# Gate products of six token blocks moved between the far pairs of the attention

## The chip, the cores and the metric

The kernel runs on the 8 cores of one Trainium2 chip. Each core does the same program on its own 16 of the 128 token chunks, every eighth one; there is no exchange between cores. A time is the device time in microseconds of the slowest core. TensorE is PE in the profile (weight loads apart as PEld), VectorE DVE, ScalarE ACT, GpSimd POOL, SyncE SP.

## What is computed

One transformer layer over 16,384 tokens of width 1024. Cut to what matters here:

```python
u = rms_norm(h, norm_mix_pre[l])
q_n, kc_n, ..., g_n, q_s, k_s, v_s, gate_a, gate_b = jnp.split(u @ w_in[l], IN_OFFSETS, axis=-1)
o_a = nsa_attention(q_n, ...)        # compressed + selected + window attention, 8 heads in 2 groups
o_b = swa_sink_attention(q_s, ...)   # sliding window of 128 with sinks
y = jax.nn.sigmoid(gate_a) * (o_a @ w_up_nsa[l]) + jax.nn.sigmoid(gate_b) * (o_b @ w_up_swa[l])
h = h + rms_norm(y @ w_out[l], norm_mix_post[l])
u = rms_norm(h, norm_mlp_pre[l])
f = jnp.square(jax.nn.relu(u @ w_mlp_in[l])) @ w_mlp_out[l]
h = h + rms_norm(f, norm_mlp_post[l])
```

`gate_a` and `gate_b` are products of u with two 1024 x 1024 parts of `w_in`. They need only u, which is known long before the attention.

## The kernel before

A core owns 16 chunks of 128 tokens. Stages A and C (to about 540 us) make keys, values, queries, the compressed keys, and store u of the own tokens in HBM (`uo_d`). Stage D is the attention, stage EF the rest.

**Stage D.** `AttnPlan` writes out the whole order. The work is cut into passes: for each chunk j and group g one over compressed keys (cmp), one over the window (win), one of the sliding window attention (swa), one over selected keys (sel). A pass is a row of pairs; a pair is two key tiles of 128 for four heads. Per pair q the loop in `pe()` writes the scores of pair q+3 (two matmuls of 512 columns into one of three buffers `psS`; near pairs and local ones add a bias by a matmul with the identity, L1141), then the values of pair q (eight matmuls of 65 columns into one of two banks `psO`, L1158). ScalarE takes one exp per pair (L1091), from `psS` into one of four `PT` buffers. The scores wait for the exp three pairs before, the values for the exp of their own pair. A sel pass of chunk j has 4j far pairs, which need no bias, and four near ones; `near_between` lays the near ones among the last far ones. The local passes of chunk j+1 come before the sel pass of chunk j.

At the end of a pass VectorE copies `psO` to one of six `OT` buffers (`NOT = 6`). While a pass accumulates in one bank of `psO`, the other is used for small work "beside" it: sums of block scores (band), transposes of selection masks (trb) and of outputs (fin). The plan puts these and VectorE's other work (norm, pick, fcopy) behind a pair by readiness, bank and an account of VectorE's time (`fits`, `place`, `force`); late ones are forced, a norm when its `OT` buffer is about to be needed. SP loads queries and the local tiles of chunk j+2 (`misc_load`, into buffers of two, `KWj[p]` and so on) when the sel pass of chunk j begins, in the order of the pairs, and waits in order. POOL casts the weights of stage EF from f32 to bf16 in HBM, one transfer of 256 KB per 12 pairs (`casts`), the gate weights first. In the last sel passes SP loads the gate weights (`Wg`) and the others into the SBUF of the keys.

**Stage EF, blocks.** The 2048 own tokens are done in eight blocks (`NE`) of 256 (`EB`). A gate unit n = 8 eb + fc is 128 features of both gates for one block: 16 matmuls of 256 columns into `pG` (L1445), then a sigmoid by ScalarE into one of 16 slots `G` (L1564). `LEAD = 12` units go first; then, for every fc, the up product (eight matmuls, L1457) is followed by the gate unit 12 ahead. VectorE multiplies and adds (L1668, L1672) into `yT`; the up product of n waits for the product of n-2. After eight of them comes z (64 matmuls, L1470), which waits for the sums; ScalarE copies and squares it, a statistics product follows at fc = 1 of the next block (L1479), and VectorE adds the residual in four parts at fc 3 to 6 (L1681, L1685). SP loads o of the next block when the last up product is done (L1378), x, u, and stores h. After the last z comes the MLP with weights loaded meanwhile by POOL.

Of the kernel before, what the change touches and what calls it, by code (L numbers as in the profile page):

```python
# [20 lines left out]
EB = 256  # L21
NOT = 6
# [40 lines left out]
class Pair:  # L63
# [3 lines left out]
    def __init__(self, ps, pi):  # L67
        self.ps, self.pi = ps, pi
        self.width = ps.width(pi)
        self.far = ps.kind == "sel" and 2 * pi < 8 * ps.j  # L70
        self.then = []
# [20 lines left out]
class AttnPlan:  # L92


    def __init__(self):
        self.ch = [Chunk(j) for j in range(NOWN)]
        self.by, self.passes, self.pairs, self.quarter_free = {}, [], [], []
        local = {(k, g): [self.run("cmp", k, g, self.ch[k].nct), self.run("win", k, g, 5), self.run("swa", k, g, 2)]
                 for k in range(NOWN) for g in range(2)}
        first = [local[0, 0], local[0, 1]]  # L100
        self.pairs += first[0][0] + first[1][0] + first[0][1] + first[0][2] + first[1][1] + first[1][2]
        for j in range(NOWN):
            for g in range(2):
                sel = self.run("sel", j, g, self.ch[j].nkt)
                self.pairs += sum(local.get((j + 1, g), []), [])
                self.pairs += near_between(sel[0:4 * j], sel[4 * j:])
        for q, pair in enumerate(self.pairs):
            ps = pair.ps
            pair.start = ps.p0 is None
            if pair.start:  # L110
                ps.p0, ps.last, ps.no = q, q + ps.npair - 1, len(self.passes)
                self.passes.append(ps)
            pair.stop = ps.last == q
        for c in range(4):
            last = self.by["sel", NOWN - 1, 1]
            self.quarter_free.append(max(q for q, pair in enumerate(self.pairs) if pair.ps is last and pair.pi // 16 == c))
        self.order_work()
# [6 lines left out]
    def order_work(self):  # L124
# [3 lines left out]
        now = dve = free = 0.0  # L128
        self.band_of, self.trb_of, self.fin_of = {}, {}, {}
# [94 lines left out]
        for q, pair in enumerate(self.pairs):  # L224
# [20 lines left out]
            while todo:  # L245
                can = [w for w in todo if (ready(w) if end else fits(w))]
                can += [w for w in todo if end and not can and w.kind == "fin"]
                if not can:
                    break
                place(min(can, key=urgency))  # L250
            late = self.passes[ps.no - NOT + 1] if pair.stop and ps.no >= NOT - 1 else None
# [12 lines left out]
        assert not todo  # L264
# [9 lines left out]
def build():  # L274
# [43 lines left out]
    wg_d = scratch("wg_d", [128, 8, 2, 1024])  # L318
# [29 lines left out]
    with root:  # L348
# [8 lines left out]
        Wg = KTf[:, 0:S].rearrange("p (k a n) -> p k a n", k=8, a=2)  # L357
# [563 lines left out]
        def stage_d():  # L921
# [3 lines left out]
            QS = [sbD(f"QS{p}", [128, 2, 512], BF16) for p in range(2)]  # L925
            KWj = [sbD(f"KWj{p}", [128, 2, 640], BF16) for p in range(2)]
            VWj = [sbD(f"VWj{p}", [128, 5 * 130], BF16) for p in range(2)]
            K2j = [sbD(f"K2j{p}", [128, 2, 256], BF16) for p in range(2)]
            V2j = [sbD(f"V2j{p}", [128, 2 * 130], BF16) for p in range(2)]
# [22 lines left out]
            win_in, swa_in, at_in = ([sem(f"{n}{p}_in") for p in range(2)] for n in ("win", "swa", "at"))  # L952
# [15 lines left out]
            casts = [(wg_d.ap()[:, kc, a, :], row(w_g[a], kc), wg_cast) for kc in range(8) for a in range(2)]  # L968
# [6 lines left out]
            def kw_load(eng, j):  # L975
                eng.dma_start(out=KWj[j % 2][0:64], in_=ko_d.ap()[:, j, 0:640].rearrange("(g d) n -> d g n", g=2)).then_inc(win_in[j % 2], 16)


            pads = [(kind, j, g) for j in range(2) for g in range(2) for kind in ("cmp", "win", "swa")]

            def pool():
# [7 lines left out]
                for n, (dst, src, cast_done) in enumerate(casts):  # L989
                    POOL.wait_ge(o_done, 12 * n + 12)  # L990
                    POOL.dma_start(out=dst, in_=src).then_inc(cast_done, 16)

            def sp():
# [5 lines left out]
                def vw_load(j):  # L999
                    SP.dma_start(out=VWj[j % 2][:], in_=vo_d.ap()[:, j, 0:650]).then_inc(win_in[j % 2], 16)  # L1000

                def swa_load(j):
                    p = j % 2
                    SP.dma_start(out=K2j[p][0:64], in_=ko_d.ap()[:, j, 640:896].rearrange("(g d) n -> d g n", g=2)).then_inc(swa_in[p], 16)
                    SP.dma_start(out=QS[p][0:64].rearrange("p g (r q) -> p (g r) q", r=4),
                                 in_=qs_d.ap().rearrange("(r d) t -> d r t", d=64)[:, :, 128 * j:128 * j + 128]).then_inc(swa_in[p], 16)
                    SP.dma_start(out=V2j[p][:], in_=vo_d.ap()[:, j, 650:910]).then_inc(swa_in[p], 16)

                def at_load(j):
                    SP.dma_start(out=atj[j % 2][:], in_=atab_in.ap()[:, j, :]).then_inc(at_in[j % 2], 16)  # L1010

# [21 lines left out]
                for pair in plan.pairs:  # L1033
                    ps = pair.ps
                    if pair.start and ps.kind == "sel" and ps.g == 0 and ps.j + 2 < NOWN:
                        misc_load(ps.j + 2)
                    if ps is plan.by["sel", NOWN - 1, 1]:
# [6 lines left out]
                    for w in pair.then:  # L1044
                        if w.kind == "fin":
# [5 lines left out]
                    if pair.stop and ps is plan.by["sel", NOWN - 1, 0]:  # L1051
                        SP.wait_ge(wg_cast, 16 * 16)
                        SP.wait_ge(s_done, ps.last + 1)
                        SP.dma_start(out=KTf[:, 0:S], in_=wg_d.ap().rearrange("p k a n -> p (k a n)")).then_inc(wg_in, 16)
                        SP.dma_start(out=uE0, in_=uo_d.ap()[:, 0:2]).then_inc(uE0_in, 16)
# [4 lines left out]
                SP.wait_ge(uE0_in, 16)  # L1060

# [35 lines left out]
            def pe():  # L1097
                def scores(q):
# [3 lines left out]
                    if pair.start and j < 2 and ps.kind != "sel":  # L1102
                        PE.wait_ge(pad_zero, 2 + pads.index((ps.kind, j, g)))
                    if pair.start:
# [3 lines left out]
                        elif ps.kind == "swa":  # L1108
                            PE.wait_ge(swa_in[p], 48 * (j // 2 + 1))
                            PE.wait_ge(ba_in, 16)  # L1110
                        else:
# [3 lines left out]
                            if ps.kind == "win":  # L1115
                                PE.wait_ge(win_in[p], 32 * (j // 2 + 1))
                    if q >= 3:
                        PE.wait_ge(exp_done, q - 2)
                    for h2 in range(pair.width):
# [11 lines left out]
                        elif ps.kind == "win":  # L1131
                            lhsT, rhs = KWj[p][0:126, g, ks], QA[p][g][0:126, 0, :]
                            biased = True
                            bias = BW[:, g, :] if i == 0 else BS[:, i + 3, g, :]
                        else:
                            lhsT, rhs = K2j[p][0:126, g, ks], QS[p][0:126, g, :]
# [7 lines left out]
                def values(q):  # L1144
# [9 lines left out]
                    for h2 in range(pair.width):  # L1154
                        e = ((2 * pair.pi + h2) * 2 + g) * 65
                        v = {"sel": VAf, "cmp": VCf, "win": VWj[p], "swa": V2j[p]}[ps.kind][:, e:e + 65]
# [10 lines left out]
                for q, pair in enumerate(plan.pairs):  # L1167
# [3 lines left out]
                    for w in pair.then:  # L1171
# [25 lines left out]
                        elif w.kind == "fin":  # L1197
# [4 lines left out]
                            mm.then_inc(m_full, 1)  # L1202

            def dve():
                for kind, j, g in pads:
                    if kind == "swa":
                        DVE.memset(K2j[j][64:126, g, :], 0.0)
                        DVE.memset(QS[j][64:126, g, :], 0.0).then_inc(pad_zero, 1)
                    elif kind == "win":
                        DVE.memset(KWj[j][64:126, g, :], 0.0).then_inc(pad_zero, 1)  # L1210
# [66 lines left out]
                for pair in plan.pairs:  # L1277
# [4 lines left out]
                    for w in pair.then:  # L1282
# [6 lines left out]
                        elif w.kind == "trb":  # L1289
# [7 lines left out]
                            DVE.wait_ge(m_free, w.no + 1)  # L1297
                        elif w.kind == "fcopy":
# [20 lines left out]
        def stage_ef():  # L1319
# [21 lines left out]
            LEAD, NG = 12, 8 * NE  # L1341
# [10 lines left out]
            uE_in = [uE0_in, uE1_in]  # L1352
            gate_mm, gated, up_mm, t_done, y_done = sem("e_gate_mm"), sem("e_gated"), sem("e_up_mm"), sem("e_t"), sem("e_y")
# [14 lines left out]
            def sp():  # L1368
                def u_load(eb):
                    if eb >= 2:  # L1370
                        SP.wait_ge(gate_mm, 8 * (eb - 1))
                    SP.dma_start(out=uE[eb % 2][:], in_=uo_d.ap()[:, 2 * eb:2 * eb + 2]).then_inc(uE_in[eb % 2], 16)

# [27 lines left out]
                u_load(1)  # L1401
                o_load(0)
                x_load(0)
                for eb in range(NE):
                    if eb + 2 < NE:
                        u_load(eb + 2)
                    if eb + 1 < NE:
                        o_load(eb + 1)
                    if eb:
# [15 lines left out]
            def pool():  # L1425
# [5 lines left out]
                POOL.wait_ge(gate_mm, 8 * NE)  # L1431
# [4 lines left out]
            def pe():  # L1436
                def gate(n):
                    eb, fc = n // 8, n % 8
                    if fc == 0:
                        PE.wait_ge(uE_in[eb % 2], 16 * (eb // 2 + 1))  # L1440
                    if n >= 2:
                        PE.wait_ge(gated, n - 1)
                    for a in range(2):
                        for kc in range(8):
                            mm = PE.matmul(pG[n % 2][:, a, :], Wg[:, kc, a, fc * 128:(fc + 1) * 128], uE[eb % 2][:, :, kc, :],  # L1445
# [113 lines left out]
            def act():  # L1559
                def sigmoid(n):  # L1560
                    ACT.wait_ge(gate_mm, n + 1)
# [286 lines left out]
```

## Time and profile before

| | us |
|---|---|
| median of 3 runs | 2503.98 |
| range of the runs | 2502.28 to 2615.6 |
| profiled execution | 2504.97 |
| its span (slowest core, core 1) | 2503.4 |
| spans of the eight cores | 2490.1 to 2503.4 |
| mean granted TensorE clock by core | 0.983 to 0.988 |

The profiled execution is 1.6 us longer than its span. The page divides the span into engines' busy time, 40 slices and the chain that ended last. Of that chain 88% is TensorE. The attention fills the slices in which ScalarE is at nine tenths or more; the blocks of stage EF lie between 1766 and 2031 us, the MLP behind them. A busy TensorE is not TensorE at its peak, since matmuls overlap: the start times of a timeline tell what one really holds.

### The profile page before, as it was taken

The numbers are of one execution on the slowest core, as the hardware profiler recorded it, in microseconds if no ns is written. First come the engines' busy times: TensorE is split into PE (matmuls) and PEld (weight loads), VectorE is DVE, ScalarE is ACT, GpSimd is POOL, SyncE is SP. The second block draws the span as 40 slices with busy tenths as digits, with TensorE's granted clock in tenths as the row PEclk, the third lists the DMA queues.
The fourth block names the chain that finished last, engine by engine and source line by source line (L and its number), as shares of the span: only waits on it lengthen the run. The fifth ranks groups of instructions, "written<-read, shape, count | busy, mean of one in ns | idle before, by whom it ended". The sixth has DMA issues, their size and how long they took to land.

```text
span 2503.4 us, 63766 instructions; the slowest of 8 cores (2490.1 to 2503.4 us)
## 1 busy us (share of the span) xinstructions
PE 2354.6 (94%) x23856; PEld 1596.4 (64%) x23856; DVE 897.1 (36%) x2191; ACT 1634.1 (65%) x1892; POOL 138.0 (6%) x247
## 2 busy tenths in 40 slices
PE   6999999887999999999999999999899989999998
PEld 3555554434556655555555555555788778888887
DVE  4777774135644322221221212100144542222222
ACT  4455451136999999999999999999333433223332
POOL 1000002610000000000000000000000000000000
PEclk9999999989999999999999999999999989999999
DMA  8779987932333222322222222103345541111100
GB/s 227 256 252 279 267 252 184 189 58 42 62 57 53 49 44 34 50 46 31 48 45 31 44 32 37 23 10 127 88 146 160 184 144 52 35 35 35 35 18 35
DMA packets 166037, 237.56 MB, mean 95 GB/s; under 512 B 63824, under 2 KB 137680, under 8 KB 155216
## 3 DMA queue, kind: packets, MB, share of 16 engines
q1 hardware_dynamic: 134672, 173.66, 23.4%
q0 software_dynamic: 30928, 59.66, 14.0%
q8 instruction: 204, 3.34, 0.6%
q14 instruction: 89, 0.73, 0.1%
q10 hardware_dynamic: 144, 0.16, 0.0%
HBM read 222.78 MB, written 73.20 MB: 118 GB/s over the span
## 4 chain that ended last, share of the span: by engine, by line
PE 88%; issue 4%; DMA 3%; DVE 3%; ACT 1%; POOL 1%; SPq 0%; DVEq 0%; ACTq 0%; POOLq 0%
PE psS L1139 25%; PE psO L1158 12%; PE pG L1531 6%; PE pZ L1554 4%; PE pU L1554 4%; PE p_v L702 4%; PE pG L1445 4%; PE psS L1141 4%; PE pU L1531 3%; PE p_kcn L673 2%; PE p_st L653 2%; PE p_vcn L673 2%; PE p_ks L673 2%; PE pU L1457 2%; PE pZ L1470 2%
## 5 line engine op out<-in xcount | busy, mean ns | idle before, releaser
L1091 ACT ACTIVATE PT<-psS 128x1024 bf16<-128x1024 f32 x912 | 931.5, 1238 | 20.8 <-PE psS L1141 11.4
L1139 PE MATMUL psS<-QA,KT 127*128 127x512 bf16 (+1 forms) x2176 | 669.6, 379 | 52.2 <-DVE QA L1295 5.8
L1158 PEld LDWEIGHTS psO<-VAf,PT 128*128 128x128 bf16 x6528 | 306.8, 97 | 196.3 <-issue 8.6
L1091 ACT ACTIVATE band<-psS 128x1024 bf16<-128x1024 f32 (+1 forms) x304 | 379.8, 1249 | 12.3 <-PE psS L1141 7.9
L1158 PE MATMUL psO<-VAf,PT 128*128 128x65 bf16 x6528 | 331.8, 193 | 0.9 <-ACT PT L1091 0.5
L1281 DVE COPY OT<-psO 128x260 f32<-128x260 f32 x128 | 54.6, 429 | 652.0 <-PE psO L1158 649.8
L1139 PEld LDWEIGHTS psS<-QA,KT 127*128 127x128 bf16 (+1 forms) x2176 | 148.4, 97 | 125.7 <-issue 108.5
L600 DVE SCALAR_TENSOR_TENSOR uTw<-xq,gn,rs 128x512 bf16<-128x512 f32 x256 | 172.4, 747 | 103.3 <-ACT rs L565 103.3
L1720 DVE TENSOR_TENSOR GH<-yT 128x512 bf16<-128x512 bf16 x128 | 54.3, 424 | 317.2 <-ACT yT L1636 317.2
L1531 PE MATMUL pG<-u,W1m 128*128 128x256 bf16 x1376 | 158.5, 273 | 0.0
L556 ACT ACTIVATE WQ<-xq 128x2048 bf16<-128x2048 f32 x64 | 120.8, 1910 | 46.0 <-DMA xq<-xb 46.0
L1141 PE MATMUL psS<-uTw,ident 128*128 128x512 bf16 x384 | 149.3, 389 | 0.0
L1531 PEld LDWEIGHTS pG<-u,W1m 128*128 128x128 bf16 x1376 | 134.6, 98 | 15.6
L1158 PEld LDWEIGHTS psO<-VAf,band 128*128 128x128 bf16 x2176 | 102.6, 97 | 65.8 <-issue 1.8
L563 ACT ACTIVATE rs<-p_st,epst 128x512 f32<-128x512 f32 x32 | 22.0, 687 | 145.0 <-PE p_st L653 145.0
L1554 PE MATMUL pZ<-GH,KT 128*128 128x256 bf16 x1024 | 114.4, 273 | 0.0
L1554 PE MATMUL pU<-GH,KT 128*128 128x256 bf16 x1024 | 114.4, 273 | 0.0
L702 PE MATMUL p_v<-WV,uTw 128*128 128x128 bf16 (+3 forms) x1024 | 111.5, 267 | 0.0
L1158 PE MATMUL psO<-VAf,band 128*128 128x65 bf16 x2176 | 110.8, 193 | 0.5 <-ACT band L1091 0.5
L1554 PEld LDWEIGHTS pU<-GH,KT 128*128 128x128 bf16 x1024 | 100.2, 98 | 11.6
L1554 PEld LDWEIGHTS pZ<-GH,KT 128*128 128x128 bf16 x1024 | 100.2, 98 | 11.6
L1636 ACT ACTIVATE yT<-pG 128x512 bf16<-128x512 f32 x86 | 51.3, 596 | 84.6 <-PE pG L1531 81.3
(228 smaller groups left out, 3065.6 us busy)
## 6 DMA issues: line engine op xcount, KB each, us to landing
xq<-xb SPq DMA_DIRECT2D x64, 1024.0 KB, 7.1
w_d<-w_m POOLq DMA_DIRECT2D x64, 256.0 KB, 4.4
xoE<-xT_own SPq DMA_DIRECT2D x8, 1024.0 KB, 6.5
W1m<-w_d POOLq DMA_DIRECT2D x8, 1024.0 KB, 6.3
ht_d<-xoE SPq DMA_DIRECT2D x8, 1024.0 KB, 7.2
KT<-w_d POOLq DMA_DIRECT2D x2, 4096.0 KB, 15.4
QA<-qn_d SPq DMA_DIRECT2D x88, 64.0 KB, 3.7
xoE<-ht_d SPq DMA_DIRECT2D x5, 1024.0 KB, 5.8
```

The lines of the kernel that those rows point to most:

```text
L556: ACT.activation(sq[:, 4 * h:4 * h + 4, :], xt[s][:, 4 * h:4 * h + 4, :], AF.Square).then_inc(squared, 1)
L600: DVE.scalar_tensor_tensor(uT[s][:, :, kc, :], xt[s][:, kc, :].rearrange("p (t n) -> p t n", t=4), gn[:, 0, kc:kc + 1], rs[s][:].rearrange ...
L673: mm = PE.matmul(pp[:], WK[:, kc, 128 * i:128 * i + 128], u[:, :, kc, :], start=(kc == 0), stop=(kc == 7))
L702: mm = PE.matmul(pv, u[:, t4, kc, :], WV[:, kc, 0:w], start=(kc == 0), stop=(kc == 7))
L1091: ACT.activation(probs(q), psS[q % 3][:, 0:pair.width, :].rearrange("p a c -> p (a c)"), AF.Exp).then_inc(exp_done, 1)
L1139: mm = PE.matmul(psS[q % 3][:, h2, :], lhsT, rhs, start=True, stop=not biased)
L1141: mm = PE.matmul(psS[q % 3][:, h2, :], ident[:], bias, start=False, stop=True)
L1158: mm = PE.matmul(psO[ps.no % 2][:, 65 * h:65 * h + 65], pr[:, h2 * 512 + 128 * h:h2 * 512 + 128 * h + 128], v, start=(pair.start and h2 == ...
L1281: DVE.tensor_copy(OT[ps.no % NOT][:].rearrange("p h e -> p (h e)"), psO[ps.no % 2][:, 0:260]).then_inc(evacuated, 1)
L1445: mm = PE.matmul(pG[n % 2][:, a, :], Wg[:, kc, a, fc * 128:(fc + 1) * 128], uE[eb % 2][:, :, kc, :], start=(kc == 0), stop=(kc == 7))
L1531: mm = PE.matmul(pH[n % 3][:, b, :], W1m[:, kc, hc * 128:(hc + 1) * 128], u2[:, kc, :], start=(kc == 0), stop=(kc == 7))
L1554: mm = PE.matmul(pF[m % 2][:, b, :], W2m[m // 2][:, hc, c0:c0 + 128], hid[:, hc, :], start=(hc == 0), stop=(hc == 31))
```

## The change

The gate products of blocks 0 to 5 (`EA = 6`, 48 units) are done in stage D between far pairs of the sel passes of chunks 4 and up, up to three matmuls behind a pair, into the bank beside the pass. The plan starts a unit when no band, pick, trb, fcopy or fin is open, the bank is free, at least eight pairs of the pass are left and the pairs q+3 to q+7 are far; while a unit is open, no band, trb or fin is placed. VectorE copies the finished unit as it is (raw, no sigmoid) to bf16, SP stores it in `gr_d`. The weights come in tiles of 256 KB (three buffers), u in pieces of two chunks (one buffer); `wg_d` is laid out by tiles, so a cast writes runs of 128 elements. To make room, local tiles have one buffer in place of two and `OT` four in place of six; the loads of the local tiles of chunk j+2 move from the sel pass of group 0 to that of group 1 and wait for the swa pass of chunk j+1. The first passes are reordered: both cmp passes of chunk 1, sel of chunk 0 group 0, the win and swa passes of chunk 1, sel of chunk 0 group 1. The 16 casts of the gate weights come one per 4 pairs.

In stage EF no unit goes ahead on TensorE; `LEAD` is 8. For the first 48 units SP loads the raw products into the slots of `G`, four units at a time (512 KB), and the sigmoid works in place. Blocks 6 and 7 have their gate units as before, beside the up products of blocks 5 and 6.

```diff
-NOT = 6
+NOT = 4
+EA = 6
@@ AttnPlan.__init__
+        second = [local.pop((1, 0)), local.pop((1, 1))]
+        self.pairs += second[0][0] + second[1][0] + self.run("sel", 0, 0, self.ch[0].nkt)
+        self.pairs += second[0][1] + second[0][2] + second[1][1] + second[1][2] + self.run("sel", 0, 1, self.ch[0].nkt)
-        for j in range(NOWN):
+        for j in range(1, NOWN):
@@ order_work
             if w.kind in ("band", "trb", "fin"):
+                if unit:
+                    return False
...
+            if steady and ps.kind == "sel" and not unit and self.units < 8 * EA and q >= again_at:
+                quiet = not any(w.kind in ("band", "pick", "trb", "fcopy", "fin") for w in todo)
+                if (quiet and free <= now and evac[ps.no - 1] <= now and ps.last - q >= 8 and
+                        all(p.far for p in self.pairs[q + 3:q + 8])):
+                    unit = Work("gate", j=self.units)
...
+            if unit:
+                pair.gates = [(unit,) + ak for ak in unit.left[0:3]]
+                unit.left = unit.left[3:]
+                if not unit.left:
+                    pair.then.append(unit)
+                    dve = free = max(dve, now + 0.6) + 0.8
+                    again_at = q + (6 if self.units % 8 == 0 else 1)
+                    unit = None
@@ stage_d, casts and POOL
-            casts = [(wg_d.ap()[:, kc, a, :], row(w_g[a], kc), wg_cast) for kc in range(8) for a in range(2)]
+            casts = [(wg_d.ap()[:, :, a, kc, :], row(w_g[a], kc).rearrange("p (f n) -> p f n", n=128), wg_cast) for kc in range(8) for a in range(2)]
...
-                    POOL.wait_ge(o_done, 12 * n + 12)
+                    POOL.wait_ge(o_done, 4 * n + 4 if n < 16 else 12 * n + 12)
@@ stage_d, SP
                     if j >= 2:
                         SP.wait_ge(mtok_done, 2 * (j - 2) + 2)
-                        SP.wait_ge(o_done, plan.by["swa", j - 2, 1].last + 1)
+                    SP.wait_ge(o_done, plan.by["swa", j - 1, 1].last + 1)
...
-                    if pair.start and ps.kind == "sel" and ps.g == 0 and ps.j + 2 < NOWN:
+                    if pair.start and ps.kind == "sel" and ps.g == 1 and ps.j + 2 < NOWN:
                         misc_load(ps.j + 2)
+                    if pair.start and ps is plan.by["sel", 4, 0]:
+                        SP.wait_ge(wg_cast, 16 * 16)
+                        u_load(0)
+                        for t in range(3):
+                            w_load(t)
+                    for unit, a, kc in pair.gates:
+                        t = 2 * unit.j + a
+                        if kc == 7:
...
+                            if a == 1 and unit.j % 8 == 7 and unit.j // 8 + 1 < EA:
+                                u_load(unit.j // 8 + 1)
+                            if t + 3 < 16 * EA:
+                                w_load(t + 3)
...
+                        if w.kind == "gate":
+                            SP.wait_ge(m_free, w.no + 1)
+                            SP.dma_start(out=gr_d.ap()[:, w.j].rearrange("p a n -> p (a n)"), in_=gst).then_inc(gst_out, 16)
@@ stage_d, PE (behind values(q) and the works of the pair) and DVE
+                        mm = PE.matmul(beside(unit)[:, EB * a:EB * a + EB], WgT[t % 3][:, kc, :], uG[:, :, kc, :],
+                                       start=(a == kc == 0), stop=(a == 1 and kc == 7))
...
+                        elif w.kind == "gate":
+                            DVE.wait_ge(m_full, w.no + 1)
+                            if w.j:
+                                DVE.wait_ge(gst_out, 16 * w.j)
+                            DVE.tensor_copy(gst, beside(w)[:]).then_inc(m_free, 1)
@@ stage_ef
-            LEAD, NG = 12, 8 * NE
+            LEAD, NG, NU = 8, 8 * NE, 8 * EA
...
+                def raw_load(h):
+                    if 4 * h < NU:
+                        if h >= 4:
+                            SP.wait_ge(t_done, 4 * h - 12)
+                        SP.dma_start(out=G[:, 4 * (h % 4):4 * (h % 4) + 4], in_=gr_d.ap()[:, 4 * h:4 * h + 4]).then_inc(raw_in[h % 4], 16)
...
-                for n in range(LEAD):
-                    gate(n)
...
                         up(eb, fc)
-                        if 8 * eb + fc + LEAD < NG:
+                        if NU <= 8 * eb + fc + LEAD < NG:
                             gate(8 * eb + fc + LEAD)
...
+                    if n < NU:
+                        ACT.wait_ge(raw_in[n // 4 % 4], 16 * (n // 16 + 1))
+                        ACT.activation(G[:, n % 16], G[:, n % 16], AF.Sigmoid).then_inc(gated, 1)
+                        return
```

## Rows read from the trace of the kernel before

**Rows 1.** Page, busy us (share of the span) and instructions by engine.
```profile
PE 2354.6 (94%) x23856; PEld 1596.4 (64%) x23856; DVE 897.1 (36%) x2191; ACT 1634.1 (65%) x1892; POOL 138.0 (6%) x247
```
**Rows 2.** Windows: us, PE, PEld, DVE, ACT, POOL busy, PEclk, DMA share, GB/s.
```profile
560.00:600.00 40.00, 30.09 (x265) 15.73 (x264) 20.29 (x76) 21.05 (x23) 0.54 (x1) 0.84 0.15 29
...
1200.00:1300.00 100.00, 94.63 (x1215) 58.41 (x1212) 23.16 (x68) 99.47 (x111) 5.21 (x10) 1.00 0.27 41
...
1760.00:1780.00 20.00, 14.73 (x111) 12.01 (x112) 1.80 (x5) 4.76 (x7) 0.00 (x0) 0.74 0.46 128
```
**Rows 3.** Timeline of PE in far pairs: start, length, instruction.
```profile
1651.03 0.59 PE L1139 MATMUL psS<-QA,KT 127*128 127x512 bf16 x2
1651.46 0.41 PE L1158 MATMUL psO<-VAf,band 128*128 128x65 bf16 x8
1651.95 0.59 PE L1139 MATMUL psS<-QA,KT 127*128 127x512 bf16 x2
```
**Rows 4.** Lines by shape, 1610 to 1700 us: count, busy us, mean ns, idle before.
```profile
L1158 PE MATMUL psO<-VAf,PT 128*128 128x65 bf16 x584 | 29.6, 193 | 0.0
```
**Rows 5.** Windows by block (end of z to end of z), then block 7's z.
```profile
1817.60:1851.60 34.00, 30.63 (x267) 26.64 (x265) 14.51 (x28) 12.54 (x17) 0.53 (x1) 0.95 0.44 132
1851.60:1880.40 28.80, 28.80 (x266) 25.82 (x264) 14.52 (x28) 12.54 (x17) 0.53 (x1) 1.00 0.48 147
...
1909.20:1943.20 34.00, 30.56 (x266) 26.35 (x265) 14.61 (x28) 12.54 (x17) 0.53 (x1) 0.95 0.58 175
1943.20:1972.90 29.70, 29.70 (x274) 26.62 (x273) 14.61 (x28) 15.00 (x20) 0.53 (x1) 1.00 0.43 142
1972.90:2003.10 30.20, 25.42 (x203) 20.71 (x202) 17.68 (x36) 10.14 (x13) 0.53 (x1) 0.89 0.64 213
2003.10:2030.80 27.70, 20.77 (x139) 15.01 (x137) 14.34 (x28) 6.47 (x8) 0.00 (x0) 0.75 0.35 110
...
2017.90:2030.80 12.90, 10.45 (x65) 7.55 (x64) 3.86 (x8) 1.79 (x3) 0.00 (x0) 0.64 0.38 119
```
**Rows 6.** Chain that ended last, around blocks 0 and 1: start, length, what.
```profile
1766.45 23.44 PE pG L1445 x192
1789.89 0.87 PE pU L1457 x8
1790.76 1.75 PE pG L1445 x16
...
1809.76 11.11 DMA oE<-obt_d
...
1844.87 6.99 PE pZ L1470 x64
```
**Rows 7.** Timeline of DVE in block 7.
```profile
2004.45 0.69 DVE L1668 TENSOR_TENSOR tE<-pU,GH 128x512 f32<-128x512 f32 x1 [6.14 <-PE pU L1457]
...
2005.66 0.68 DVE L1668 TENSOR_TENSOR tE<-pU,GH 128x512 f32<-128x512 f32 x1
...
2009.97 0.69 DVE L1668 TENSOR_TENSOR tE<-pU,GH 128x512 f32<-128x512 f32 x1
...
2012.70 0.68 DVE L1668 TENSOR_TENSOR tE<-pU,GH 128x512 f32<-128x512 f32 x1
```
**Rows 8.** Timeline of PE in block 7; idle before and its releaser in brackets.
```profile
2006.33 1.03 PE L1479 MATMUL pSt<-zsq,ones 128*128 128x256 bf16 x8 [1.25 <-ACT zsq L1583]
...
2017.90 1.96 PE L1470 MATMUL pZ<-yT,KT 128*128 128x256 bf16 x7
2022.22 8.81 PE L1470 MATMUL pZ<-yT,KT 128*128 128x256 bf16 x57 [2.35 <-DVE yT L1672]
```
**Rows 9.** Tile oE (256 KB a load), its loads' time to landing.
```profile
DMA to landing us min/median/max: 3.0/5.4/11.1
```
**Rows 10.** Lines by shape, 1610 to 1700 us, a copy from psO.
```profile
L1308 DVE COPY oTs<-psO 128x512 bf16<-128x512 bf16 x2 | 0.8, 424 | 3.0 <-PE psO L1201 3.0
```
**Rows 11.** Waits of ACT, 538 to 640 us: total, times, longest.
```profile
ACT PT L1091 <- PE psS L1141: 10.3, 11, 4.2
```

More of the change, by code:

```diff
@@ L70, in __init__ @@
         self.far = ps.kind == "sel" and 2 * pi < 8 * ps.j
-        self.then = []
+        self.then, self.gates = [], []
 class Work:
@@ L128, in order_work @@
         now = dve = free = 0.0
+        unit, self.units, again_at = None, 0, 0
         self.band_of, self.trb_of, self.fin_of = {}, {}, {}
@@ L250, in order_work @@
                 place(min(can, key=urgency))
+            if steady and ps.kind == "sel" and not unit and self.units < 8 * EA and q >= again_at:
[3 more added lines that the diff above has]
+                    unit = Work("gate", j=self.units)
+                    unit.no, unit.beside, unit.left, nm = nm, ps, [(a, kc) for a in range(2) for kc in range(8)], nm + 1
+                    if ps.no + 1 < len(self.passes):
+                        self.passes[ps.no + 1].works_before = nm
+                    self.units += 1
+            if unit:
[6 more added lines that the diff above has]
+                    unit = None
             late = self.passes[ps.no - NOT + 1] if pair.stop and ps.no >= NOT - 1 else None
@@ L263, in order_work @@
                     force("trb", ahead.ps.j, ahead.ps.g)
-        assert not todo
+        assert not todo and not unit and self.units == 8 * EA, self.units
         for ps in self.passes:
@@ L317, in build @@
     uo_d = scratch("uo_d", [128, 16, 8, 128])
[L318 removed]
+    wg_d = scratch("wg_d", [128, 8, 2, 8, 128])
+    gr_d = scratch("gr_d", [128, 8 * EA, 2, EB])
     wuo_d = scratch("wuo_d", [128, 16, 1024])
@@ L924, in stage_d @@
             QA = [[QA00 if p == g == 0 else sbD(f"QA{p}{g}", [128, 5, 512], BF16) for g in range(2)] for p in range(2)]
[L925 to L929, printed above, removed]
+            QS = sbD("QS", [128, 2, 512], BF16)
+            KWj, K2j = sbD("KWj", [128, 2, 640], BF16), sbD("K2j", [128, 2, 256], BF16)
+            VWj, V2j = sbD("VWj", [128, 5 * 130], BF16), sbD("V2j", [128, 2 * 130], BF16)
+            uG = sbD("uG", [128, 2, 8, 128], BF16)
+            WgT = [sbD(f"WgT{i}", [128, 8, 128], BF16) for i in range(3)]
+            gst = band[:, 2:4, :].rearrange("p i n -> p (i n)")
             atj = [sbD(f"atj{p}", [128, 310], BF16) for p in range(2)]
@@ L951, in stage_d @@
             esink_done = sem("esink_done")
-            win_in, swa_in, at_in = ([sem(f"{n}{p}_in") for p in range(2)] for n in ("win", "swa", "at"))
+            win_in, swa_in, at_in = sem("win_in"), sem("swa_in"), [sem(f"at{p}_in") for p in range(2)]
+            ug_in, wgt_in, tile_mm, gst_out = sem("ug_in"), [sem(f"wgt{i}_in") for i in range(3)], sem("gate_tile_mm"), sem("gst_out")
             qa_in = [[qa00_in if p == g == 0 else sem(f"qa{p}{g}_in") for g in range(2)] for p in range(2)]
@@ L975, in kw_load @@
             def kw_load(eng, j):
-                eng.dma_start(out=KWj[j % 2][0:64], in_=ko_d.ap()[:, j, 0:640].rearrange("(g d) n -> d g n", g=2)).then_inc(win_in[j % 2], 16)
-            pads = [(kind, j, g) for j in range(2) for g in range(2) for kind in ("cmp", "win", "swa")]
+                eng.dma_start(out=KWj[0:64], in_=ko_d.ap()[:, j, 0:640].rearrange("(g d) n -> d g n", g=2)).then_inc(win_in, 16)
+            pads = [(kind, j, g) for j in range(2) for g in range(2) for kind in ("cmp", "win", "swa") if j == 0 or kind == "cmp"]
             def pool():
@@ L1101, in scores @@
                     p, g, j = ps.j % 2, ps.g, ps.j
-                    if pair.start and j < 2 and ps.kind != "sel":
+                    if pair.start and (ps.kind, j, g) in pads:
                         PE.wait_ge(pad_zero, 2 + pads.index((ps.kind, j, g)))
@@ L1202, in pe @@
                             mm.then_inc(m_full, 1)
+                    for unit, a, kc in pair.gates:
+                        t = 2 * unit.j + a
+                        if kc == 0:
+                            PE.wait_ge(wgt_in[t % 3], 16 * (t // 3 + 1))
+                        if a == kc == 0:
+                            PE.wait_ge(evacuated, unit.beside.no)
+                            PE.wait_ge(m_free, unit.no)
+                            PE.wait_ge(ug_in, 16 * (unit.j // 8 + 1))
+                        mm = PE.matmul(beside(unit)[:, EB * a:EB * a + EB], WgT[t % 3][:, kc, :], uG[:, :, kc, :],
+                                       start=(a == kc == 0), stop=(a == 1 and kc == 7))
+                        if kc == 7 and a == 0:
+                            mm.then_inc(tile_mm, 1)
+                        if kc == 7 and a == 1:
+                            mm.then_inc(m_full, 1)
             def dve():
@@ L1352, in stage_ef @@
             uE_in = [uE0_in, uE1_in]
+            raw_in = [sem(f"e_raw{i}_in") for i in range(4)]
             gate_mm, gated, up_mm, t_done, y_done = sem("e_gate_mm"), sem("e_gated"), sem("e_up_mm"), sem("e_t"), sem("e_y")
```

66 lines of the change are left out of this document (40 added, 26 removed).

## The prediction

> **What bounds the kernel now.** I read the tenths of the page first, then busy time by stretch, then single instructions of a far pair, then the block stage by its chain and timeline. The page gives TensorE 94% of the span and ScalarE 65% [rows 1]; that is an average over stages with different limits, and the change moves work between two of them.
>
> The attention runs from about 540 to 1757 us. In a steady 100 us there ScalarE is busy 99.47 us with 111 instructions, TensorE 94.63 us [rows 2]. ScalarE has no room: one exp of a 128x1024 pair per 0.90 to 0.92 us is the pace. TensorE's 95% has to be taken apart, because its matmuls overlap: in a far pair two score matmuls start at 1651.03, the eight value matmuls at 1651.46, the next scores at 1651.95 [rows 3]. A pair takes 0.92 us. The scores hold the array 0.43 us. The eight value matmuls are busy 0.41 us together but 193 ns each [rows 3, 4], so they start (0.41 - 0.193)/7 = 0.031 us apart and hold it 0.25 us. That is 0.68 us of work in 0.92 us; the other 0.24 us TensorE waits for an exp.
>
> The block stage (mixing and gates, up to the MLP at 2030.8) is another world. Its blocks are shown from the end of one z product to the next [rows 5]. In block 2, and in block 3 that repeats it, TensorE is busy all of 28.8 us at full clock; blocks 1 and 4 take 34.0 us with transfers late. Blocks 6 and 7 are what matters here: the second half of 6 and all of 7 have no gate products left to do, since these run 12 units ahead. Block 7 so lacks 14 us of TensorE work (8 units of 1.75 us [rows 6]) and still takes 27.7 us.
>
> **What block 7 says.** This is the row on which I build most, because blocks 1 to 4 of the changed kernel do what block 7 does now. Two things take the place of the gates. First VectorE: a gated sum alone comes every 1.2 us (2004.45 to 2005.66), one with a quarter of the residual behind it every 2.7 us (2009.97 to 2012.70) [rows 7]; TensorE needs 0.87 us for the up product, waits for the squares before the statistics (1.25 us), then for VectorE, and the z product starts 14.8 us after the block did [rows 5, 8]. Second the clock: with those waits the granted clock is 0.75 over the block and 0.64 over its z product, which takes 12.9 us [rows 5]; it waits 2.35 us for the last sums and runs partly at the lower of the two levels, 1.2 GHz, against 6.99 us in a fed block [rows 6]. The Trainium skill, TensorE: Matmul & The Clock Gate, section "HAM oscillation", says that a loop of matmul bursts with waits between them keeps falling back to the half clock, and that the product has to be kept fed; it speaks against taking filler work out of a stage. Block 7 agrees (0.75); by that rule the four blocks give 15 us, without it 38 us, and the latter is a rival below.
>
> **The change, part by part.**
>
> *Gate products into the attention.* 48 units (six blocks of eight), 16 matmuls each, 768 in all, at 0.109 us (1.75 us for 16 [rows 6]): 83.9 us of TensorE, three matmuls per far pair. A gate pair then costs TensorE 0.68 + 0.33 = 1.01 us against ScalarE's 0.92. The unit of six pairs (3, 3, 3, 3, 3, 1) falls 5 x 0.09 = 0.45 us behind, gets 0.13 us back in the last pair, and 0.24 us in each pair without gates; the planner holds the bank 1.4 us past a unit, two such pairs, before the next. What hides it: scores are written three pairs ahead, so when exp q ends, two more pairs lie ready, 1.83 us of ScalarE work, and the next scores need about 0.7 us of that. A lateness up to 1.1 us costs nothing; 0.45 is inside. Lower bound 0, upper bound all 84 us if the pace of these pairs is TensorE's after all. Busy time of TensorE leaves only 5.4 us in 100 [rows 2]; 48 units of eight pairs last 353 us, so by that row alone 19 us would be free and 65 us added. The Trainium skill, Trainium Kernel Development and Optimization, "Reading a trace", holds matmul busy time to be a bad measure because matmuls are pipelined and points to the weight loads; the trace agrees (58 us of weight loads in 100 where matmuls show 95). I take +2 us, since the start times in [rows 3] are nearer to "hidden" than the busy share is.
>
> *Weight tiles, u, raw stores.* 96 loads of 256 KB, six of 512 KB, 48 stores of 256 KB on SP's queue. A tile is asked for when the tile three before it is done, two tiles and a pause (about 8 pairs, 7.3 us) before use. The nearest loads of 256 KB, the o loads in the more crowded block stage, land in 3.0 to 11.1 us, 5.4 at the median [rows 9]; the DMA share in the attention is 0.27 [rows 2]. Hidden, unless SP is held: it runs in order and waits there for the copy of each unit, for local tiles and for the end of passes. u is asked for once per eight units, with six pairs (5.5 us) of pause. VectorE copies each unit (128x512 from PSUM: 0.69 us where a product is taken with it, 0.42 us for a bf16 copy [rows 7, 10]), 48 x 0.69 = 33 us more on an engine that is busy 23 us in 100 [rows 2]. Cost 0.
>
> *Local tiles in one buffer, four OT buffers, first chunks reordered, casts of the gate weights three times as often and in 256-byte pieces.* All of this bites at the opening. There ScalarE waits for VectorE's chain of selection: busy 21.05 of 40 us at 560 to 600, longest wait for biased scores 4.2 us [rows 2, 11]. With one buffer the loads for chunk 2 are issued when chunk 1's last local pair is done and used about five pairs (4.6 us) later, with 3 to 5.4 us to land [rows 9]. With four OT buffers a normalization is forced two passes sooner, ahead of bands and picks on VectorE. Bounds: -4 us (the second chunk's compressed scores, which start that chain, come earlier) to +8 us (two waits of the 4.2 us kind). I take +3. From chunk 4 on passes are long enough for all of it: 0.
>
> *Block stage.* Block 0: now 12 units of gates (23.4 us) come first, and the block ends at 1817.6 [rows 5, 6]. After: first raw gates and o rows must land (about 5.5 us after 1766.4, by [rows 9]), the clock is partly at its lower level after the boundary (0.74 in [rows 2]), so four up products take about 1.75 us and four 1.2 us by VectorE (no residual yet): 11.8 us, then z between 7 and 12.9, say 10: end near 1794, -24 us. Blocks 1 to 4: 125.6 us now, 4 x 27.7 = 110.8 as block 7, plus 3 us for an o load late once, as 11.11 us in [rows 6] was: -12 us. Block 5: all its eight units of gates remain beside it, 29.7 to 29.7. Block 6 has eight instead of four: 30.2 to about 29, -1 us. Block 7 as before. MLP: unchanged, and its weights are still asked for a block ahead.
>
> Sum: +2 +3 -24 -12 -1 = -32 us, against the profiled execution (2504.97 us, span 2503.4): 2473. It lies 1 us from the median of the runs shown (2503.98), which I ignore: **2472 us**.
>
> **Rivals.**
> *The block stage keeps its full clock* (speaks for it: at the start of block 7 the ups do run at full speed; against: 0.75 there). A block is then 14.8 + 6.99 + 0.2 = 22 us, 4 x 5.7 = 23 us less, and 4 us less in block 0: 2445.
> *The block stage is bound by transfers.* Raw gates add 1 MB per block where 0.5 MB of u goes, in less time; at 132 to 175 GB/s now [rows 5], with o loads as the wait of two blocks. If the blocks stay at their present mean of 31.4 us: +12 to +15 on my sum, 2487.
> *The attention pays* (the other side). The place is the far pair with gates: when a tile is late, or the pair's pace is TensorE's, ScalarE runs dry once lateness passes 1.1 us, of which the unit itself uses 0.45. Each further 0.65 us per unit costs 48 x 0.65 = 31 us and eats the gain; that is where it decides. By the busy row (65 for my 2) it is 2535, if nothing is hidden 2554. For it: SP's queue is long and in order. Against: the 0.24 us wait in every pair.
> *The change saves nothing because VectorE paces the blocks as much as the gates did* is the near end of the second rival; block 0's 24 us stay in any case.
>
> **Chances.** Forecast (2455 to 2487) 0.54; full clock (2440 to 2454) 0.18; transfers (2487 to 2502) 0.15; attention pays (2502 and above) 0.13, a third of it put beyond 2554, where opening and blocks miss too. Two per cent, 50 us, is about what a measurement of this kernel can tell from no change: faster by more 0.19, within 0.77, slower by more 0.04. The range 2443 to 2506 leaves out the far ends of the first and last rival.
>
> **What would show it.** ScalarE still busy 99 us in 100 with 111 instructions in the far passes, and the attention ending within 5 us of 1757. First z product done near 1794 (before: 1817.6), blocks 1 to 4 near 27 to 28 us with a granted clock of 0.7 to 0.9. Wrong if ScalarE waits for scores in far pairs, if SP's queue shows weight tiles landing after use, or if blocks 1 to 4 take 22 us.

## The result, and the profile after

The changed kernel takes 2481.58 us in the median of 4 runs, the kernel before 2503.77: a ratio of 0.9912, 95% interval 0.9894 to 0.993, so 22 us less (18 to 27). Each kernel had one run in a slower state of the chip (2615.6 and 2612.24 us), and the ratio is of the others. The forecast was 32 us less, 2472. The profiled execution after took 2483.35 us, its slowest core, core 0, 2481.8. The stages ahead of the attention, which the change doesn't touch, end between 532 and 545 us from core to core and run to run; so all that follows compares stages, as medians over the eight cores of a profiled execution, cut at the start times of exps and matmuls that the written-out order assigns to passes.

| us, median of eight cores | before | after |
|---|---|---|
| opening: first exp to chunk 4's first sel pass | 161.9 | 168.5 |
| from there to chunk 8's first pass (no gates yet) | 157.8 | 157.8 |
| from there to chunk 15's first sel pass (38 units) | 780.2 | 782.0 |
| chunk 15, sel of group 0 (5 units) | 58.7 | 58.3 |
| chunk 15, sel of group 1 (5 units) | 57.8 | 65.1 |
| last exp to the end of block 0's z | 62.1 | 37.1 |
| blocks 1, 2, 3, 4 | 30.0, 28.8, 28.8, 31.6 | 27.1, 27.3, 27.4, 27.3 |
| blocks 5, 6, 7 | 29.7, 30.5, 26.9 | 29.7, 28.8, 26.6 |
| MLP to the end | 472.5 | 472.5 |

The attention grew from 1216.3 to 1232.4 us, the way from its last exp to the MLP shrank from 268.7 to 231.3. The windows of core 0 after (columns as in [rows 2]): a steady stretch of the attention, then blocks 2, 4 and 7, from end of z to end of z.

```profile
1200.00:1300.00 100.00, 97.26 (x1298) 63.13 (x1296) 26.77 (x74) 99.49 (x112) 4.63 (x9) 1.00 0.36 72
...
1842.60:1869.10 26.50, 18.83 (x138) 14.12 (x136) 14.32 (x28) 12.02 (x17) 0.53 (x1) 0.87 0.57 179
...
1896.70:1924.10 27.40, 18.47 (x139) 14.06 (x137) 14.31 (x28) 12.02 (x17) 0.53 (x1) 0.88 0.68 206
...
1982.60:2009.10 26.50, 18.87 (x138) 14.19 (x136) 14.41 (x28) 6.47 (x8) 0.00 (x0) 0.87 0.70 245
```

ScalarE is as full as in [rows 2], 99.49 us and 112 instructions in 100 us, though TensorE did 64 gate products there (four units, 7.0 us at 109 ns). The blocks without gates (2 and 4) look like block 7 of [rows 5], not like a fed block less 14 us: 138 or 139 matmuls instead of 266, and only 2.3 and 1.4 us less time (median of the cores 1.5 us), with a granted clock of 0.87 and 0.88.

The timeline of TensorE after, in far pairs that carry gates (as [rows 3] before):

```profile
1714.56 0.60 PE L1192 MATMUL psS<-QA,KT 127*128 127x512 bf16 x2
1714.99 0.41 PE L1211 MATMUL psO<-VAf,PT 128*128 128x65 bf16 x8
1715.24 0.49 PE L1264 MATMUL psO<-uG,WgT 128*128 128x256 bf16 x3
1715.57 0.60 PE L1192 MATMUL psS<-QA,KT 127*128 127x512 bf16 x2
```

From scores to scores 1.01 us, without a wait. The same view eight us later, in the last sel pass:

```profile
1722.77 0.38 PE L1264 MATMUL psO<-uG,WgT 128*128 128x256 bf16 x2
1729.36 0.37 PE L1264 MATMUL psO<-uG,WgT 128*128 128x256 bf16 x1 [6.21 <-DMA WgT<-wg_d]
1729.52 1.06 PE L1192 MATMUL psS<-QA,KT 127*128 127x512 bf16 x2
```

A weight tile is 6.21 us late, and the next scores take 1.06 us in place of 0.60, at the lower clock after the pause (granted clock 0.50 from 1729.3 to 1732.8 us). The tile's own view after, the last line of it being its loads' time to landing:

```profile
L1043 SPq DMA_DIRECT2D WgT<-wg_d x96: 319/320/498, 709.3 to 1744.3; - x96
...
  DMA WgT<-wg_d: 6.2, 1
...
DMA to landing us min/median/max: 2.5/2.8/12.5
```

Of 96 loads the median lands in 2.8 us and the slowest in 12.5. SP had put the 4 MB of the gate weights for the blocks (16.8 us to landing) in its queue at 1710.43 us, when the scores of the sel pass of group 0 were done; the next three tiles, from 1716.71 us on, took 12.5, 10.2 and 7.6 us, and the first of them is the one that TensorE waits for. On the other seven cores the slowest tile took 9.4 to 12.1 us. And the opening: ScalarE's waits from 545 to 714 us (total, times, longest):

```profile
ACT PC L1144 <- PE psO L1238: 16.5, 2, 8.5
ACT PT L1144 <- PE psS L1194: 8.0, 11, 2.7
```

L1238 are the block scores (band): the exp of a cmp pass (tile PC) writes into a buffer that the band of the chunk before still reads. The kernel before has this wait too, but shorter (its core 1, 538 to 701 us):

```profile
ACT PC L1091 <- PE psO L1185: 4.7, 2, 2.4
```

There the wait for biased scores was 10.9 us in that stretch (10.3 in the shorter one of [rows 11]); it fell to 8.0, while the wait for the band rose from 5.7 (4.7 and 1.0 at two lines) to 16.5.

### The profile page after: what moved, and what is told of

The parts are those of the page before. It is cut to its first block, busy times and chain, and to the rows that moved or that the text cites. A ratio compares the mean times of both kernels' runs of the same rounds, so it can differ in the third digit from the quotient of the medians.

```text
span 2481.8 us, 64408 instructions; the slowest of 8 cores (2467.7 to 2481.8 us)
## 1 busy us (share of the span) xinstructions
PE 2311.0 (93%) x23856; PEld 1573.7 (63%) x23856; DVE 925.6 (37%) x2233; ACT 1633.2 (66%) x1892; POOL 140.0 (6%) x247
## 4 chain that ended last, share of the span: by engine, by line
PE 84%; DVE 5%; DMA 5%; issue 3%; ACT 1%; POOL 1%; SPq 0%; DVEq 0%; ACTq 0%; POOLq 0%
PE psS L1192 24%; PE psO L1211 12%; PE pG L1613 6%; PE pZ L1636 5%; PE pU L1636 5%; PE psS L1194 4%; PE p_v L727 4%; PE psO L1264 3%; PE pU L1613 3%; PE pZ L1554 3%; DMA xq<-xb 2%; PE p_st L678 2%; PE p_ks L698 2%; PE p_vcn L698 2%; PE p_kcn L698 2%
## 5 line engine op out<-in xcount | busy, mean ns | idle before, releaser
L1144 ACT ACTIVATE PT<-psS 128x1024 bf16<-128x1024 f32 x912 | 911.6, 1169 | 26.7 <-PE psS L1192 14.8
L1144 ACT ACTIVATE band<-psS 128x1024 bf16<-128x1024 f32 (+1 forms) x304 | 358.6, 1179 | 9.5 <-PE psS L1192 4.2
L1192 PEld LDWEIGHTS psS<-QA,KT 127*128 127x128 bf16 (+1 forms) x2176 | 168.2, 98 | 71.3 <-issue 46.9
L1369 DVE CAST band<-psO 128x512 bf16<-128x512 f32 x48 | 33.2, 691 | 292.7 <-PE psO L1264 292.7
L1264 PE MATMUL psO<-uG,WgT 128*128 128x256 bf16 x768 | 131.6, 273 | 6.3 <-DMA WgT<-wg_d 6.2
```

What stands on the lines that cost most here:

```text
L1144: ACT.activation(probs(q), psS[q % 3][:, 0:pair.width, :].rearrange("p a c -> p (a c)"), AF.Exp).then_inc(exp_done, 1)
L1192: mm = PE.matmul(psS[q % 3][:, h2, :], lhsT, rhs, start=True, stop=not biased)
L1264: mm = PE.matmul(beside(unit)[:, EB * a:EB * a + EB], WgT[t % 3][:, kc, :], uG[:, :, kc, :], start=(a == kc == 0), stop=(a == 1 and kc == 7))
```

## Experiments

**1. Is it the 4 MB load?** In the last sel passes:

```diff
                             if t + 3 < 16 * EA:
                                 w_load(t + 3)
+                            if t + 3 == 16 * EA - 1:
+                                SP.wait_ge(s_done, plan.by["sel", NOWN - 1, 0].last + 1)
+                                SP.dma_start(out=KTf[:, 0:S], in_=wg_d.ap()...
+                                SP.dma_start(out=uE0, ...
...
-                    if pair.stop and ps is plan.by["sel", NOWN - 1, 0]:
-                        SP.wait_ge(wg_cast, 16 * 16)
-                        SP.wait_ge(s_done, ps.last + 1)
-                        SP.dma_start(out=KTf[:, 0:S], in_=wg_d.ap()...
-                        SP.dma_start(out=uE0, ...
```

> The changed kernel, with the 4 MB load of the gate weights (and its u) put behind the last weight tile on SP's queue; before it stood ahead of the last sel pass, where five units of gates still run. Theory: the last pass takes 66 us because a weight tile landed behind that load; it falls to 58 to 59 us, the attention (first to last exp) from 1232 to about 1224.5 us, the whole from 2480 to about 2473. If the load then lands late for the blocks, up to 5 us come back there. Rival: the pass is slow because TensorE falls behind with the gate products; it stays at 65 to 66 us.

The last pass took 58.0 us and the attention 1224.5; the time was 2473.13. Tile WgT of that run:

```profile
  issue: 0.4, 1
  DMA uG<-uo_d: 0.3, 1
...
DMA to landing us min/median/max: 2.5/2.9/5.8
```

On this core, core 0, TensorE waits for no tile any more, and the slowest lands in 5.8 us (7.1 on any core). The way from the last exp to the MLP stayed (232.2). So the 7 us are the load's, and TensorE's lateness in the five units of this pass costs next to nothing (58.0 us here, 57.8 in the kernel before).

**2. What are a block's gates worth?** `EA = 6` became `EA = 4`.

> The changed kernel with 32 units (four blocks) in the attention in place of 48. Theory: the units end before chunk 15's sel passes, so the attention is 8 us shorter (1224), and blocks 3 and 4, which get their gates back, go from 27.3 to about 28.8 us each since TensorE runs at its full clock with them: net -5 us, about 2475. Rival: a block's gates are worth their TensorE time, 14 us; then blocks 3 and 4 take about 41 us and the whole is 20 us longer.

Attention 1224.1, blocks 3 and 4 28.8 us each (27.4 and 27.3 in the changed kernel), 2477.77 in all. Putting 14 us of TensorE work back into a block makes it 1.5 us longer. Two blocks' gates are therefore worth 3 us, and the last ones cost 7 where they were put, behind the 4 MB. The 2477.77 us of one execution lie inside the range of the changed kernel (2477.64 to 2483.35), so the whole shows no difference; the stages do.

**3. VectorE or the clock?** `filler(fc, n)` issues n matmuls of 256 columns into a bank of `pG` that nobody reads. In blocks 1 to 4 and 7:

```diff
                         up(eb, fc)
+                        if 1 <= eb < EA - 1 or eb == NE - 1:
...
+                            if fc == 1:
+                                filler(fc, 8)
+                            if fc in (4, 5, 6, 7):
+                                filler(fc, 16)
```

> The changed kernel with matmuls that nobody reads (operands at hand, into a free bank) in blocks 1 to 4 and 7: 8 after the second up product, 16 after each of the last four, 72 a block, 7.9 us of TensorE at full clock. Theory: these blocks lose their time to the lower clock, so with TensorE kept busy the z product goes from 12 to 13 us to about 7 us and a block from 27.3 to 22.5 to 24 us; five blocks give 17 to 22 us, about 2460. Rival: VectorE alone paces them; the blocks stay at 27 us or grow by up to 7 us each.

2471.6 us, a smaller gain than expected; the blocks took 24.9 us each, on every core but for block 1 (25.5). TensorE's timeline in block 2 of the changed kernel, around its z product, then the same of the run with fillers (its block 2 begins at 1832.46):

```profile
1842.69 1.91 PE L1541 MATMUL pU<-oE,KT 128*128 128x256 bf16 x16
...
1861.37 8.05 PE L1554 MATMUL pZ<-yT,KT 128*128 128x256 bf16 x57 [2.34 <-DVE yT L1758]
```

```profile
1849.09 0.93 PE L1554 MATMUL pZ<-yT,KT 128*128 128x256 bf16 x7
1851.15 6.38 PE L1554 MATMUL pZ<-yT,KT 128*128 128x256 bf16 x57 [1.13 <-DVE yT L1770]
1857.37 0.82 PE L1541 MATMUL pU<-oE,KT 128*128 128x256 bf16 x6
```

```profile
1832.46:1857.37 24.91, 23.18 (x210) 20.12 (x208) 14.33 (x28) 12.03 (x17) 0.53 (x1) 1.00 0.60 194
```

Both theories hold a part. The eighth matmul of z waits for VectorE's last sum, and that comes 18.7 us after the block's start in both kernels (1861.37 - 1842.69, 1851.15 - 1832.46), and so in blocks 2 and 7 of all eight cores of both runs: fillers don't move it. (VectorE is busy 14.3 of the 18.7 us; before its first and its third product it waits for TensorE.) Behind that sum the 57 remaining matmuls take 8.05 us at a mixed clock, 6.38 at the full one (window: 1.00). A block without gates is VectorE's 18.7 us plus 6.2; the lower clock adds 1.6 to 2.4 us to that.

**4. The opening.** Four kernels; first the new order of the chunks alone, in the kernel before:

> The kernel before with the new order of the first chunks alone (two buffers of local tiles, six OT buffers, casts and blocks as before). First exp to the start of chunk 4's first sel pass is 162.8 us in the kernel before and 168.4 in the changed one. Theory: the order costs it, since the cmp passes of chunk 1 come early and their exps wait for the block scores of chunk 0 to leave the shared buffer: 167 to 169 us, the whole +4 to +6. Rival: the single buffers or the early normalizations cost it: 162 to 164 us, the whole unchanged.

165.5 us, half of the loss, between what theory and rival said. ScalarE's waits in it, 540 to 706 us:

```profile
ACT PT L1094 <- PE psS L1144: 17.8, 20, 5.0
ACT PC L1094 <- PE psO L1188: 8.8, 2, 8.6
```

The 8.6 us wait for the band comes with the order alone. Then four OT buffers alone, in the kernel before:

> The kernel before with four OT buffers in place of six and nothing else. First exp to chunk 4's first sel pass is 161.9 us before, 165.5 with the new order alone, 168.5 in the changed kernel; 3 us are unexplained. Theory: the normalizations forced two passes sooner stand ahead of the selection chain on VectorE: 164 to 166 us. Rival: the single buffers of the local tiles or the denser casts cost them; then 161 to 163 us.

168.0 us: more than expected. Here no single wait grows much; the waits that the kernel before has too are each somewhat longer (541 to 704 us):

```profile
ACT PT L1091 <- PE psS L1141: 12.3, 13, 5.0
ACT PC L1091 <- PE psO L1185: 7.2, 2, 3.8
...
ACT PT L1091 <- PE psS L1139: 6.9, 6, 4.0
```

In the kernel before (538 to 701 us) they are 10.9, 4.7 and 4.1 us.

The order with single buffers of the local tiles (`[sbD(...)] * 2`, loads behind the swa pass):

> The kernel before with the new order of the first chunks and with one buffer for the local tiles (six OT buffers, casts per 12 pairs, blocks as before). The order alone gives an opening of 165.5 us, the whole set of the change 168.5. Theory: the loads into single buffers are hidden behind the pairs between, 165 to 166.5 us. Rival: they are the rest of the opening's loss; 168 to 169 us.

165.9 us, 0.4 more than without: at the median the single buffers are hidden. But the cores differ more (164.3 to 169.5 us, against 165.2 to 166.3 with the order alone), so on some of them the buffers may cost something. The casts at one per 12 pairs in the changed kernel:

> The changed kernel with one cast per 12 pairs throughout, as before; the first u and weight tiles are asked for at chunk 6's first sel pass in place of chunk 4's (the first unit runs in chunk 7). Theory (the casts in 256-byte pieces crowd the opening's loads): opening 168.5 to 165 or 166 us. Rival: the casts cost nothing; 168 to 169 us.

165.9 us, 2.6 less: the denser casts are part of it. (The first weight tiles are asked for at chunk 6 here, which is after the opening.) Another order:

> The changed kernel with another order of chunk 1's local passes: only cmp of group 0 ahead of chunk 0's first sel pass, cmp of group 1 behind it, so that its exp waits less for chunk 0's block scores (8.5 us in one wait now). Theory (the order alone costs 3.6 us): 165 to 166 us. Rival: VectorE's chain of selections bounds the opening whatever the order; the wait moves to the mask of the sel pass and it stays at 168 to 169 us.

173.1 us, outside of what theory and rival said; its longest waits are 8.8 us for the band and 5.8 us for biased scores. The band's total fell from 16.5 to 12.0 us, but the waits of the exps for biased scores (into PT and band, as the view names the tiles) rose from 11.0 to 21.1: moving one wait made the next one longer.

**5. Six OT buffers again.** `NOT = 6`, and two weight tiles to make room.

> The changed kernel with six OT buffers again; the room comes from two weight tiles in place of three. Theory: the four OT buffers cost most of the opening (six to four alone cost 6.1 us in the kernel before), so it falls from 168.5 to about 165.5 us, what the new order alone gives; two tiles are enough, since one lands 2.8 us after its issue and is used 5 pairs (4.9 us) later: stretches of chunks 8 to 15 stay at 782 us. Rival: the single buffers of the local tiles bound the opening; it stays at 168 to 169 us.

The run took 2488.08 us. Its opening took 166.7 us, so the buffers give back 1.8 of 6.6 us, not 3 (from core to core 163.7 to 168.6). But two tiles are too few, against what I expected: the stretch from chunk 8's first pass took 788.0 us (782.0 with three), the last pass 68.5. TensorE's waits from 900 to 1700 us show it:

```profile
PE psO L1264 <- DMA WgT<-wg_d: 4.1, 5, 1.8
```

**6. Versions that beat both.**

> Both gains together: the 4 MB load behind the last weight tile, and the matmuls that nobody reads in blocks 1 to 4 and 7. Theory: the two are independent (one in the last sel pass, 7 us; one in the blocks, 12 us: 24.9 in place of 27.3 us a block), so about 2480 - 19 = 2461 us, 0.983 of the kernel before, with the attention at 1224.5 us and the blocks at 24.9. Rival: the load now lands when the blocks start and collides with the raw loads there; then block 0 or 1 is 4 to 8 us longer and less than 14 us are left.

2463.24 us, 0.9841 of the kernel before (0.9819 to 0.9863). Attention 1224.9, blocks 2 to 4 at 24.9, and from the last exp to the MLP 220.9 us (219.5 with the fillers alone): the two gains are independent within 1.4 us.

> The 4 MB load behind the last weight tile, the matmuls that nobody reads in blocks 1 to 4 and 7, six OT buffers with two weight tiles, and one cast per 12 pairs. Theory: opening 163 to 165.5 us in place of 168.1, the rest as in the run with the first two: about 2459 us, 0.982 of the kernel before. Rival: the parts of the opening are not additive, as VectorE's chain bounds it; 2462 to 2464 us as without them.

Opening 166.1 us, but the stretch from chunk 8's first pass 788.5 and the last pass 60.9: the two tiles eat more than the opening gives. Its profiled execution took 2470.13 us; there is no ratio for it.

> The 4 MB load behind the last weight tile, the matmuls that nobody reads in blocks 1 to 4 and 7, and one cast per 12 pairs; three weight tiles and four OT buffers as in the changed kernel. Theory: the denser casts alone cost the opening 2.6 us (168.5 to 165.9), so 2463 becomes about 2461 us, 0.983 of the kernel before. Rival: with four OT buffers the opening's wait moves elsewhere and nothing is gained; 2463.

2463.09 us, 0.9843 (0.9824 to 0.9863). The opening fell to 165.7 us, the same 2.4 to 2.6 us by the casts as above, and the attention to 1221.8, as expected, but the whole cannot be told from the version without: 3 us are inside the interval.

## Why the prediction missed a third of the gain

The forecast was 32 us less, measured 22: inside the range, the likeliest case, within two per cent. The steps in turn.

*Block stage, -24 -12 -1.* Measured 268.7 to 231.3, -37.4 against -37. So close a match is in part luck. Blocks 1 to 4 fell by 119.2 - 109.1 = 10.1, against 12 from 125.6 - 113.8: the two ends were too long by 6.4 and 4.7 us, since core 1, which I read, waited longest for transfers before, and its block 7 was longer than most. Block 6 fell by 1.7 (1). Block 0's way from the last exp fell by 25.0 (24), but its parts were off. On core 0 after:

```profile
1798.31 9.84 PE L1541 MATMUL pU<-oE,KT 128*128 128x256 bf16 x64 [13.36 <-DMA oE<-obt_d]
1807.98 1.06 PE L1554 MATMUL pZ<-yT,KT 128*128 128x256 bf16 x7
1809.90 6.38 PE L1554 MATMUL pZ<-yT,KT 128*128 128x256 bf16 x57 [0.86 <-DVE yT L1758]
```

SP begins the loads at 1788.58, so the first up product waits 9.7 us for o (5.5 forecast), the up products take 9.7 (11.8) and z 8.3 (10): a later start and a shorter rest cancel. Block 7 of the kernel before was the right block to read: it had run without gates all along. The working named both VectorE and the clock, but gave the clock too much of the 27.7 us; experiment 3 measures the shares. Of what a fed block of 28.8 us keeps without its gates, 24.9 is VectorE's chain with the end of z behind it, 1.6 to 2.4 the clock.

*The rival of the full clock, 22 us a block,* was mis-sized by 2.9 us: it took z as beginning 14.8 us after the block, but only seven of its matmuls do; the eighth waits for the last sum, at 18.7 (and at 19.1 in my own [rows 8], 2022.22 less 2003.10). With the clock held at 1.00 the block is 24.9, so the clock alone cannot bring it to 22. The rule of the Trainium skill, TensorE: Matmul & The Clock Gate, "HAM oscillation", that bursts with waits between them fall back to the lower clock, held in this trace (0.87 without filler, 1.00 with it). What the clock cost here was 1.6 to 2.4 us a block, where I had weighed 5.7.

*Gate products into the attention, +2.* It was +1.8 in the stretch with 38 units, at a pair of 1.01 us, as worked out; the 2 itself was a choice between 0 and 65, not a sum. The 1.8 are the gates': that stretch keeps 780.2 us in the runs with the new order, with four OT buffers or with single buffers and no gates, and takes 781.0 with 32 units. The busy share of [rows 2] said 5.4 us of room in 100; the start times of [rows 3] said 0.24 us in each pair, and ScalarE stayed at 99.5. The reading of the Trainium skill, Trainium Kernel Development and Optimization, "Reading a trace", that matmul busy time misleads, held in this trace: busy went from 94.63 to 97.26 where 7.0 us of gate products were added.

*Weight tiles, "Cost 0".* This step failed: +7.3 us in the last pass. I priced a tile by the loads of its own size and said that SP's order might hold it, but did not follow where the last units run. Their place is fixed by the plan's conditions: the first unit comes in chunk 7, the last ten in chunk 15. There SP issues 4 MB for the blocks, as the code and my own description of the kernel say, ahead of a tile that is needed 6 us after its own issue. The mechanism was named (a late tile, with 1.1 us of cover) as the third rival; it stopped TensorE once, not in 48 units. The raw stores were also put too high, at 256 KB; they are 128 KB each; no term of the sum used that size.

*Opening, +3.* The sign was right, the size not: +6.6. I had taken the earlier cmp passes of chunk 1 as a possible gain; their exps wait for the block scores of chunk 0, up to 8.5 us. Single buffers, which I had priced, cost 0.4. Alone the order costs 3.6, the OT buffers 6.1; in the changed kernel the casts account for 2.6 and the OT buffers for 1.8. The parts don't add up, since each edit moves the wait. That VectorE's chain of selection sets the opening would explain this, but no run here shows it, and how the parts share the 6.6 us stays open.

Together: -37.4 + 1.8 + 7.3 + 6.6 = -21.7. Of the 10 us that were missed, the opening accounts for 3.6 and the late tile for 7.3. Of the prediction's own signs, ScalarE's pace in the far passes and the blocks' 27.3 us at a clock of 0.87 came as said; the attention ended not within 5 us of 1757 but at 1772 (median of the cores), and one weight tile landed after its use.

## What to carry to other kernels

Before work is moved out of a stage, look in the profile for a place where that stage already runs without it: its length there is what is left, and it can be far from the length less the work. Where work is moved into gaps, judge the gaps by start times, and follow the queue that feeds the work to its very last use, because a large transfer for the next stage is put in the same queue near the end. When a stage has become one of waits, even matmuls that nobody reads can be worth issuing: here five blocks of them saved 12 us (231.3 to 219.5).

## What I had not expected of the hardware

Seventy-two unread matmuls in a block made it shorter, 27.3 to 24.9 us, by keeping the granted clock at 1.00 rather than 0.87. And a load of 256 KB issued 6.3 us behind one of 4 MB on the same queue took 12.5 us to land, against a median of 2.8; with all of them ahead of it, none on that core took more than 5.8. Whether another queue would have spared it was not tried.
